# Zero rows that widen a 64-row score matmul to 128 rows

### What is the reference?

```python
qb = _rms_norm(qb.reshape(B, S, SWA_HEADS, HEAD_DIM), swa_q_g[layer])
kb = _rms_norm(kb.reshape(B, S, SWA_KV_HEADS, HEAD_DIM), swa_k_g[layer])
yb = _swa_attention(qb, kb, vb, swa_sinks[layer])
# inside _swa_attention, for the band of keys kb of each chunk of 64 queries:
logits = jnp.einsum('bcqhgd,bcshd->bchgqs', qc, kb).astype(jnp.float32) * (Dh ** -0.5)
logits = logits - slopes[:, :, None, None] * dist
...
p = jax.nn.softmax(jnp.concatenate([logits, sink], axis=-1), axis=-1)[..., :WK]
```

### Which lines change?

GpSimd fills partitions 64 to 127 of QSa with zeros, after the attention of branch A is through and its own earlier work is done. The first score matmul of each head then contracts over all 128 partitions of QSa and of the keys; the upper 64 add zero. TensorE waits for the memset once, before the first score. The count that a later wait on GpSimd's memsets asks for goes up by one.

```diff
     def gpsimd(pool):
         pool.wait_ge(attended, 1)
+        pool.wait_ge(u_lo[1], 1)
+        pool.memset(QSa[HD:P].bitcast(F32), 0.0).then_inc(made, 1)
+        pool.wait_ge(made, 1)
         pool.memset(ones[:], 1.0).then_inc(made, 1)
...
             if b == 0 and pair == 0:
                 pe.wait_ge(small_in, 48)
+                pe.wait_ge(made, 1)
                 pe.wait_ge(out_act, 6)
                 pe.wait_ge(out_dve, 4)
...
-                    nc.tensor.matmul(bank, QSa[0:HD, h, b * P:(b + 1) * P], keys[0:HD], start=True, stop=False)
+                    nc.tensor.matmul(bank, QSa[:, h, b * P:(b + 1) * P], keys, start=True, stop=False)
                     mm = nc.tensor.matmul(bank, QSb[:, h, b * P:(b + 1) * P], keys, start=False, stop=True)
...
-                pe.wait_ge(made, 1)
+                pe.wait_ge(made, 2)
                 pe.wait_ge(sum_step, S_APPLIED)
```

### What does the profiler show before the change?

The page is one execution under the profiler, slowest core; times in us unless marked ns, Lnnn a source line. Parts: engine busy times, 40 slices in busy tenths (PEclk is TensorE's granted clock), DMA queues, the critical chain, the costliest instruction groups (busy, mean ns, idle before and its releaser), DMA issues.

```text
span 534.4 us, 10118 instructions; the slowest of 8 cores (529.0 to 534.4 us)
## 1 busy us (share of the span) xinstructions
PE 481.0 (90%) x3452; PEld 442.0 (83%) x3452; DVE 338.7 (63%) x517; ACT 285.3 (53%) x543; POOL 36.4 (7%) x28
## 2 busy tenths in 40 slices
PE   0279988999999999999889989879999999989996
PEld 0268977889999999997689989869899987989996
DVE  2477696556645344436576686667757777978782
ACT  1093323564646364557577674847677445774230
POOL 0000000000000000022001611001130000000000
PEclk9999999999999999999999999979999889999999
DMA  7999421226242122110355451311078454532701
GB/s 205 323 323 323 173 94 40 80 79 186 92 158 79 41 82 103 53 34 15 111 132 125 118 95 71 111 45 52 31 252 325 159 197 154 168 115 80 277 21 59
DMA packets 24893, 69.17 MB, mean 129 GB/s; under 512 B 2090, under 2 KB 12778, under 8 KB 21626
## 3 DMA queue, kind: packets, MB, share of 16 engines
q1 hardware_dynamic: 24844, 68.53, 40.9%
HBM read 63.17 MB, written 1.18 MB: 120 GB/s over the span
## 4 chain that ended last, share of the span: by engine, by line
PE 62%; DVE 14%; ACT 9%; issue 9%; DMA 3%; SPq 1%; DVEq 1%; ACTq 0%
PE bank L319 13%; PE bank L310 4%; PE bank L312 4%; PE bank L311 4%; PE bank L964 3%; DMA w_ada<-in_w_ada 3%; PE bank L982 2%; PE bank L359 2%; PE bank L970 2%; PE bank L948 2%; PE bank L1451 2%; PE bank L1452 2%; PE bank L1453 2%; DVE w_sum L646 2%; PE bank L949 2%
## 5 line engine op out<-in xcount | busy, mean ns | idle before, releaser
L310 PE MATMUL bank<-WK_hi,x_hi 128*128 128x512 f32 x128 | 52.9, 413 | 5.5 <-DVE WV_lo L638 5.5
L319 PEld LDWEIGHTS bank<-WV_hi,x_hi 128*128 128x128 f32 x256 | 47.4, 189 | 10.2
L319 PE MATMUL bank<-WV_hi,x_hi 128*128 128x264 f32 (+1 forms) x256 | 51.8, 284 | 0.0
L319 PE MATMUL bank<-WV_lo,x_hi 128*128 128x264 f32 (+1 forms) x256 | 51.7, 284 | 0.0
L319 PE MATMUL bank<-WV_hi,x_lo 128*128 128x264 f32 (+1 forms) x256 | 51.7, 283 | 0.0
L311 PE MATMUL bank<-WK_lo,x_hi 128*128 128x512 f32 x128 | 51.0, 398 | 0.0
L312 PE MATMUL bank<-WK_hi,x_lo 128*128 128x512 f32 x128 | 50.9, 397 | 0.0
L1199 DVE TENSOR_TENSOR Plo<-bank,Phi 128x512 fp32r<-128x512 f32 x48 | 31.6, 685 | 13.5 <-ACT Phi L1082 12.3
L964 PE MATMUL bank<-Phi,Vs 128*128 128x128 f32 x192 | 36.3, 279 | 3.7 <-DVE Y L1204 3.7
L319 PEld LDWEIGHTS bank<-WV_hi,x_lo 128*128 128x128 f32 x256 | 39.5, 189 | 0.0
L319 PEld LDWEIGHTS bank<-WV_lo,x_hi 128*128 128x128 f32 x256 | 39.4, 189 | 0.0
(11 more groups left out here) (301 smaller groups left out, 1331.9 us busy)
## 6 DMA issues: line engine op xcount, KB each, us to landing
raw<-in_w_units SPq DMA_DIRECT2D x16, 1024.0 KB, 6.6
w_ada<-in_w_ada SPq DMA_DIRECT2D x16, 512.0 KB, 11.5
x_row<-in_x_rows SPq DMA_DIRECT2D x16, 512.0 KB, 3.8
x_raw<-in_x_blocks SPq DMA_DIRECT2D x14, 512.0 KB, 4.3
unit_raw<-in_w_units SPq DMA_DIRECT2D x7, 1024.0 KB, 8.9
w_raw<-in_w_in SPq DMA_DIRECT2D x8, 512.0 KB, 19.3
w_gate<-in_w_ada SPq DMA_DIRECT2D x8, 512.0 KB, 4.1
Ka<-K SPq DMA_DIRECT2D x7, 512.0 KB
```

What stands on the lines that cost most here:

```text
L310: nc.tensor.matmul(out, hi, WKh[:, k, :], start=k == 0, stop=False)
L319: mm = nc.tensor.matmul(out, x, w[:, k, cols], start=first and k == 0, stop=last and k == KT - 1)
```

### What were the times without the change?

| | |
|---|---|
| time, median of 3 runs | 536.17 us (534.6 to 538.46) |
| profiled execution | 535.97 us |
| its span, slowest of 8 cores | 534.4 us (529.0 to 534.4) |
| PE busy | 481.0 us, 90% |
| PEld (weight load) busy | 442.0 us, 83% |
| DVE busy | 338.7 us, 63% |
| ACT busy | 285.3 us, 53% |
| POOL busy | 36.4 us, 7% |
| PE's share of the chain that ended last | 62% |

### What was predicted before the run?

TensorE was taken to bound the score stage, busy 100% from 441.2 to 455 us. Four calls' 5.8 us, shorter steps, a smaller first-call saving and new waits were summed to about 5.6 us off: 530.6 us, range 528.0 to 534.0.

### Did it help?

Change in run time: -0.76%.

| | before | after |
|---|---|---|
| time, median of 20 runs | 537.65 us | 534.64 us |
| ratio of after to before | | 0.9924, 95% interval 0.9901 to 0.9948 |
| slowest core's span in the profiled execution | 534.4 us | 529.8 us |
| PE busy | 481.0 us | 474.4 us |
| POOL busy | 36.4 us | 38.2 us |

The ratio leaves disturbed runs out, so it isn't that of the two medians. On 536.17 us it is 4.1 us less, about 532.1 us. 5.6 us had been forecast, and "over 1% faster" had been given the larger chance; it came out at 0.76%.

A forecast was written before the change was run, and what follows sets the result against it.

The forecast's parts named there:

- over 1% faster: Whole kernel: time falls by more than 1%, chance 0.53, against 0.44 for within 1% and 0.03 for slower.
- The size of the call: Score calls on TensorE: eight matmuls at 0.12 us take 0.96 us instead of 2.41 us, saving 1.45 us a call.
- The step into a call: TensorE's step into each score call, 0.21 us, should shrink by about 0.1 us each.
- new waits for VectorE: Last score call: VectorE's adding of the distance penalty soon paces it, giving TensorE 0.3 to 0.8 us of waits.
- The memset: GpSimd's added zero fill, at most 3.3 us from near 403.6 us, is hidden before the first score matmul at 434.4 us.
- The way to a slower time: Memset slows VectorE by up to 3.3 us at 403 to 420 us, score spacing stays 0.31 us: 539.5 us; slower 0.03.
- The lower clock behind the first call: Projections there start 0.21 us apart; saving may be only about 0.7 us at first, unless the shorter call avoids the drop.
- Later stages hang on TensorE and should shift with it: Stages behind the scores: they should move earlier along with TensorE; no loss was given for them.

### Why the saving in the scores came as predicted and the whole fell 1.5 us short

**The main cause.** The gain comes from the changes of row count. Before, the score matmuls alternated between 64 and 128 rows, and the matmul behind every change took 0.38 us instead of 0.28 us and spaced the starts by 0.31 us instead of 0.12 us. With equal matmuls, but every second head in the other order so that 4 of the 8 changes of a call fall away, a call took 1.71 us instead of 2.41 us, and the kernel 0.9939 (0.9915 to 0.9963) of its time; 0.19 us a change, in either direction. With all at 128 rows a call takes 0.96 us. The Trainium skill, TensorEngine Tiling (Array Packing), Key Properties, says that a change of the tiling mode drains TensorE. That fits the trace, which lists the two kinds of score matmul as `64*128` and `128*128` and shows the price of each change, 0.19 us, though not the drain itself.

**The size of the call: right.** The prediction put 1.45 us on a call by the spacing of the projections, and that is the difference, 2.41 - 0.96. The step into a call shrank from 0.21 to 0.12 us, as it had said. It also allowed 0.3 to 0.8 us of new waits for VectorE. From the first to the last score the kernel after takes 13.2 to 13.3 us where the cores with full clock took 18.2 to 18.3 us before: 5.0 us. By 0.19 us a change, 32 changes are 6.1 us, of which about 0.2 us lie outside that stretch; 0.8 to 0.9 us of new gaps came in by the timeline, at the upper end of what was allowed. The largest is ahead of the last call, where two starts stand 0.58 us apart instead of 0.12 us; the list of waits puts 0.3 us of that down to VectorE. The wider rows themselves cost nothing: 0.28 us a matmul, as the 64-row ones that stand behind a 64-row one. The Trainium skill, TensorE: Matmul & The Clock Gate, Why this matters for your kernels, says that a single matmul with a contraction of 32 rows takes the same time as one with 128. Here the same holds for 64 rows, 0.28 us either way.

**The memset: right.** It took 1.81 us, under the 3.3 us allowed for it, and it is hidden. With the memset and its waits alone the kernel stood at 0.9984 (0.9967 to 1.0001). The way to a slower time that the prediction named, VectorE held up by the memset, did not happen.

**The lower clock behind the first call: wrong.** The prediction named only about 0.7 us of saving for that call, because the projections behind it ran at the lower clock, 0.50 of full speed. It had left open that a shorter call avoids the drop, and so it was: the granted clock is 1.00 in that place. Its sum doesn't carry the loss either. 5.8 us for four calls and 0.4 us for the steps into them, less 0.75 us for the first call and 0.3 to 0.8 us of waits, are 4.7 to 5.2 us; the 5.6 us comes out only with the first call in full. That it lies near the mean saving in the scores, 5.8 us with the lower clock gone there, is in part luck.

Among the profiled cores with all 64-row matmuls in the old order (the kernel before, the memset alone, and the old kernel with the split of one weight unit moved to a later place) 17 of 24 spent 19.7 us or more in the scores instead of 18.3 us, and 6 of 8 did so, in proportion, with half the changes (16.8 against 15.3 us). With 128 rows throughout it was none of 32. TensorE stands idle for 1.3 us just ahead of that call in all of them. The 23 cores that slowed down are exactly those of the 32 that took 31.3 us or more from the reciprocal to the first score, and all but one show the clock of 0.50 there as well; the other nine took 30.8 us. Of the 32 cores with 128 rows, 29 took 31.3 us or more ahead of the scores, at the same clock of 0.50, and none slowed down in the scores. So the drop behind the first call came only with alternating rows, and only on cores that had been slowed ahead of the scores. That the alternation is what lowers the clock is a reading of these counts; no run varied the idle time alone.

**"Later stages hang on TensorE and should shift with it": wrong, and here the gain went.** Between the first and the last matmul of the weights with the values the cores took 18.6 to 18.7 us before and 19.3 us or 20.9 us after. The side engines did not have enough idle time to follow. The timelines of ScalarE, VectorE and TensorE in the kernel after, core 5, one engine after the other, lead to the matmul that waits (`Shi` and `Slo` are the high and the low part of the softmax weights, `U_hi` and `U_lo` those of a unit of projection weights, `o_low` and `Y` belong to the group before):

```profile
464.62 1.91 ACT L1629 ACTIVATE U_hi<-raw 128x2048 fp32r<-128x2048 f32 x1
466.55 0.60 ACT L1689 ACTIVATE o_low<-bank 64x512 f32<-64x512 f32 x1
467.17 1.09 ACT L1682 ACTIVATE Shi<-bank 128x512 fp32r<-128x512 f32 x2
...
466.63 2.29 DVE L1759 TENSOR_TENSOR U_lo<-raw,U_hi 128x2048 fp32r<-128x2048 f32 x1 [1.61 <-ACT U_hi L1629]
468.84 0.84 DVE L1821 TENSOR_TENSOR Y<-bank,o_low 64x256 f32<-64x256 f32 x2
469.71 1.29 DVE L1815 TENSOR_TENSOR Slo<-bank,Shi 128x512 fp32r<-128x512 f32 x2
...
470.55 0.47 PE L1554 MATMUL bank<-Shi,VS 128*128 128x512 f32 x1 [1.90 <-DVE Slo L1815]
```

The copy `U_hi`, 1.91 us, and VectorE's subtraction `U_lo`, 2.29 us, are for a weight unit that is needed later. They stand in the two engines' order ahead of what TensorE waits for: VectorE stands idle for `U_hi`, then takes `U_lo` and `Y`, and only then `Slo`, though `Shi` was done by 468.3 us. The same order stood there before, but ScalarE still had slack in that stage and waited for TensorE, as its timeline of core 5 shows in the last bracket (idle before, and what ended it):

```profile
456.36 0.60 ACT L1668 ACTIVATE gates<-bank 128x512 f32<-128x512 f32 x1 [1.84 <-PE bank L1453]
463.89 0.59 ACT L1685 ACTIVATE o_low<-bank 64x512 f32<-64x512 f32 x1 [0.32 <-PE bank L1550]
```

After, neither of the same two operations waits for TensorE:

```profile
454.57 0.58 ACT L1672 ACTIVATE gates<-bank 128x512 f32<-128x512 f32 x1
460.96 0.59 ACT L1689 ACTIVATE o_low<-bank 64x512 f32<-64x512 f32 x1 [0.21 <-ACT gates L1672]
```

From its first exponential to that `Shi`, the idle times in ScalarE's timeline of core 5 add up to 3.2 us before and 0.5 us after. It also began late: ahead of the exponentials it waited 2.8 us instead of 1.1 us for `top`, VectorE's maximum of the scores. With half the changes, when the scores saved 2.9 us, the same idle times were still 0.8 us on core 0, `o_low` still waited 0.31 us for TensorE, and the weighing took 18.6 to 18.7 us: that saving arrived whole. With 5.0 us the slack was used up.

So TensorE arrived earlier and waited 1.9 us instead of 1.4 us; the stage gave back 0.7 us on every core. On 5 of the 8 cores the lower clock followed that longer wait and took 1.5 us more (20.9 against 19.3 us). In another profiled execution of the same kernel it was 2 of 8. With the wait at 1.4 us it was none of 24 cores. With `U_hi` and `U_lo` moved behind `Shi` and `Slo` this wait is gone, and so is the lower clock in the weighing, on all of 16 cores. In one profiled execution each on one chip that move took about 1.0 us more off each core beside the kernel after (ratios 0.9872 and 0.9909), while on the kernel before it gave nothing (1.0001): the wait moved on to the stage behind the weighing, from 0.6 or 0.7 to 1.9 us, and the lower clock followed it there on 6 of 24 cores. At full clock 4.4 of the 5.0 us came through the weighing. The stage is thus bound by the order of the side engines' work once TensorE comes early enough, somewhere between the 2.9 us that arrived whole and the 5.0 us that did not.

**The balance.** Up to VectorE's last addition: 5.04 us saved in the scores at full clock; 0.74 us more on average, because 3 of 8 cores lost their slow stretch there; 1.65 us lost on average in the weighing; 0.30 us lost ahead of the scores, because 7 cores instead of 3 had the lower clock there, which comes and goes without the change too (on 6 of 8 cores with half the changes, where there is no memset). That leaves 3.8 us of 126.7 us. A further 0.28 us came at the very end, a term that the prediction did not have: from the last addition to the end of the span it is 3.5 us before and 3.2 us after. It is 3.2 us with the memset alone as well, and in every trace with the memset GpSimd's last two semaphore operations stand 0.08 us apart, on all 40 cores, where they stand 0.41 to 0.44 us apart on all 24 without it. So this part goes with the memset and not with the rows; why, no run shows. Together that is 4.1 us, what the measured ratio, 0.9924, stands for; with one profiled execution on either side some of that closeness is chance. The forecast of 5.6 us had a term for the scores and none for the weighing. Scaled to the 536.17 us of before the measured ratio gives 532.1 us, inside the range; that the gain is over 1%, the likelier side in the forecast, did not come, and in a second comparison with the kernel before the kernel after stood at 0.9909 (0.9878 to 0.9939).

### What carries over to other kernels?

Look for matmuls of fewer rows between full ones: read the starts, and where equal columns are spaced wider at a change of row count, fill the missing rows with zeros once, or reorder so that equal row counts stand together. Price a saving on the busiest engine only up to the next stage in which that engine already waits for another (here 1.4 us for `Slo`), and measure the other engine's idle time ahead of that wait: here it was 3.2 us, a saving of 2.9 us arrived whole and one of 5.0 us did not. Behind that point the other engine's order decides, and work in it that is not needed yet is what to move, but follow the wait to where it goes: here most of it came back one stage later. A clock drop seen in the profile is not a fixed cost of its place: ask whether the change removes what comes just before it, and whether a longer wait makes a new one.

### What was unexpected of the hardware?

The lower clock followed an idle time of TensorE of 1.9 us in 7 of 16 cores and one of 1.4 us in none of 24, at the same place in the weighing; with that wait moved one stage on, it followed 1.9 us there in 6 of 24 cores. It also followed an idle time of 1.3 us with eight alternating matmuls behind it in 17 of 24 cores, and with eight full ones in none of 32. With half the changes it was 6 of 8. All these 23 cores had been slowed once before, ahead of the scores (22 at a clock of 0.50, one at 0.81). Such a stretch costs about 1.5 us, on some cores 2.9 us, as much as the saving of one or two score calls. And one memset more on GpSimd went with a program end that is 0.3 us shorter, on every one of 64 profiled cores.
